# Fox values projected token-major with the weights moving, ahead of a re-ordered sequence of thirty steps

**Profiler page.** One profiled execution on the slowest core, in us unless ns is written; L12 is line 12 of the kernel. 1 busy time (PEld: TensorE's weight loads), 2 busy tenths in 40 slices (PEclk: granted clock), 3 DMA queues, 4 the chain that ended last, 5 costly groups with the idle time before them and its releaser, 6 DMA issues.

```text
span 1789.2 us, 23346 instructions
## 1 busy us (share of the span) xinstructions
PE 1768.6 (99%) x8472; PEld 1437.7 (80%) x8472; DVE 689.3 (39%) x1141; ACT 697.5 (39%) x1120; POOL 798.7 (45%) x368
## 2 busy tenths in 40 slices
PE   9999999999999999999999999999999999999997
PEld 7888888887887777787888888888866888888886
DVE  5222230077867874235352222200775522222002
ACT  5322231165554577784352223221425433222212
POOL 2444444466565433334454444444532444444442
PEclk9999999999999999999999999999999999999998
DMA  5322233322333221112322223322351222322231
GB/s 176 103 94 94 94 100 100 123 84 91 104 115 109 71 71 37 49 49 86 101 94 95 94 94 98 101 94 94 101 142 59 95 94 99 100 94 94 97 103 71
DMA packets 50495, 168.23 MB, mean 94 GB/s; under 512 B 6264, under 2 KB 7032, under 8 KB 50304
## 3 DMA queue, kind: packets, MB, share of 16 engines
q1 hardware_dynamic: 47088, 161.34, 27.5%
q10 hardware_dynamic: 3344, 6.05, 1.1%
HBM read 161.84 MB, written 2.11 MB: 92 GB/s over the span
## 4 chain that ended last, share of the span: by engine, by line
PE 94%; DVE 3%; issue 1%; ACT 1%; DMA 0%; POOL 0%; SPq 0%; DVEq 0%; ACTq 0%; POOLq 0%
PE bank L503 26%; PE bank L505 26%; PE bank L504 26%; PE bank L723 8%; PE bank L768 2%; PE bank L794 2%; PE bank L891 1%; PE bank L785 1%; DVE input_low L1371 0%; DVE tile L1388 0%; DVE bank L1521 0%; PE bank L582 0%; PE bank L774 0%; DVE mem_out_low L1660 0%; ACT tile L1203 0%
## 5 line engine op out<-in xcount | busy, mean ns | idle before, releaser
L436 POOL TENSOR_TENSOR weights_low<-raw_weights,weights_high 128x1024 fp32r<-128x1024 f32 x292 | 705.3, 2418 | 903.4 <-ACT weights_high L990 881.3
L503 PE MATMUL bank<-input_high,weights_high 128*128 128x512 f32 x1424 | 557.6, 392 | 0.4 <-DVE input_low L1371 0.3
L504 PE MATMUL bank<-input_high,weights_low 128*128 128x512 f32 x1424 | 554.5, 389 | 0.0
L505 PE MATMUL bank<-input_low,weights_high 128*128 128x512 f32 x1424 | 554.5, 389 | 0.0
L990 ACT CAST weights_high<-raw_weights 128x1024 fp32r<-128x1024 f32 x294 | 306.3, 1044 | 308.4 <-DMA raw_weights<-weights 290.3
L503 PEld LDWEIGHTS bank<-input_high,weights_high 128*128 128x128 f32 x1424 | 267.8, 188 | 58.9 <-issue 3.5
L505 PEld LDWEIGHTS bank<-input_low,weights_high 128*128 128x128 f32 x1424 | 267.5, 188 | 55.9
L504 PEld LDWEIGHTS bank<-input_high,weights_low 128*128 128x128 f32 x1424 | 267.7, 188 | 55.0 <-issue 0.2
L503 PE MATMUL bank<-hidden_high,weights_high 128*128 (+1 forms) x528 | 205.4, 389 | 0.0
L504 PE MATMUL bank<-hidden_high,weights_low 128*128 (+1 forms) x528 | 205.4, 389 | 0.0
L505 PE MATMUL bank<-hidden_low,weights_high 128*128 (+1 forms) x528 | 205.4, 389 | 0.0
(11 more groups left out here) (243 smaller groups left out, 1843.2 us busy)
## 6 DMA issues: line engine op xcount, KB each, us to landing
raw_weights<-weights SPq DMA_DIRECT2D x294, 512.0 KB, 3.4
out_t<-out_t SPq DMA_DIRECT2D x8, 256.0 KB, 2.1
residual<-x_t SPq DMA_DIRECT2D x6, 256.0 KB, 5.9
glu_stacked<-glu_padded ACTq DMA_DIRECT2D x24, 64.0 KB, 3.9
glu_stacked<-glu_padded SPq DMA_DIRECT2D x24, 64.0 KB, 3.8
mem_in<-mem_t ACTq DMA_DIRECT2D x1, 1024.0 KB, 4.8
tile<-forget_sums ACTq DMA_DIRECT2D x4, 256.0 KB, 3.5
raw_weights<-weights SPq DMA_DIRECT2D x3, 256.0 KB, 5.7
```

Source lines behind the costliest of these rows:

```text
L436: pool.tensor_tensor(wl[:, u % RING, :], raw[:, u % RING, :], wh[:, u % RING, :].bitcast(F32), ALU.subtract).then_inc(low_done, 1)
L503: pe.matmul(out, wh[:, u % RING, w], rh, start=start, stop=False)
L504: pe.matmul(out, wl[:, u % RING, w], rh, start=False, stop=False)
L505: return pe.matmul(out, wh[:, u % RING, w], rl, start=False, stop=stop)
```

**Timings so far.**

| what | value |
|---|---|
| median of the timed runs | 1790.74 us |
| the profiled execution's own time | 1791.0 us |
| its span in the profile | 1789.2 us, mean granted clock 0.995 |
| TensorE matmuls busy | 1768.6 us (99%) |
| VectorE, ScalarE, GpSimd busy | 689.3, 697.5, 798.7 us |
| the in-projection steps in this stage | about 361 to 567 us |
| VectorE busy in 455 to 567 us | 85.8 us of 112 |
| VectorE reciprocal, 512 and 256 columns wide (L1521) | 3.36 and 1.75 us |
| TensorE waits in 350 to 575 us: for the low squares (L636) | 1.7 us in 5 waits |
| the same: for the summed squares (L574) | 0.8 us in 1 wait |

**Task.**

```python
h = h + 0.5 * swiglu(rmsnorm(h, ffn1_norm), ffn1_w_gate, ffn1_w_up, ffn1_w_down)
u = rmsnorm(h, mix_norm)
fq, fk, fv, ff, dq, dk, dv, iq, ik, iw, mq, g = split(u @ w_in)     # fq, fk, fv, dq, iq, mq: 512 wide
fq, fk = rmsnorm(fq per head), rmsnorm(fk per head)
o_a = fox_attention(fq, fk, fv, log_sigmoid(ff + b_forget))
dq, dk = rope(rmsnorm(dq)), rope(rmsnorm(dk));  iq, ik = rope(iq), rope(ik)
o_b = dsa_attention(dq, dk, dv, iq, ik, iw, k_sel=128)
km, vm = split(rmsnorm(mem) @ w_mem_kv)                             # 256 memory tokens
km, mq = rmsnorm(km), rmsnorm(mq);  o_c = memory_attention(mq, km, vm)
h = h + sum(sigmoid(g) * (branches @ w_branch)) @ w_out
h = h + 0.5 * swiglu(rmsnorm(h, ffn2_norm), ...)                    # then the second block
```

**Patch.** The four `fv` steps leave the sequence. Their weights are laid out anew (a unit holds two chunks of 128 input features by all 512 value features) and come first, as four units U_IN to U_IN+3 in which the activations are loaded (128 tokens at a time) and the weights move, so that the values come out token-major in four banks, one for 128 tokens each, and VectorE scales each row by its token's factor straight into `fox_v`. No transposes of `fv` remain. The sum of squares and the spread of the factor are placed inside the third and fourth of these units. The other thirty steps then run one at a time, from `ik` on, in another order: `km, mq, vm, dq` and the like where `fv, km, vm, dq` stood, and `dk, iq` at the end. U_ST is the first unit of the thirty steps; `gate_unit` and the take of VectorE count from it instead of U_IN.

```diff
--- before.py
+++ after.py
@@ -64,15 +64,18 @@
-IN_STEPS = (["ik"] + ["fq"] * 4 + ["fk"] * 4 + ["iq", "mq", "iq", "dq"] + ["fv", "km", "vm", "dq"] * 3
-            + ["fv", "km", "vm", "dk", "mq", "iq", "mq", "mq", "iq"])
+FV_UNITS = 4
+FV_BANKS = (1, 0, 2, 3)
+IN_STEPS = (["ik"] + ["fq"] * 4 + ["fk"] * 4 + ["iq", "mq", "iq", "dq"] + ["km", "mq", "vm", "dq", "km", "iq", "vm", "dq",
+                                                                          "km", "mq", "vm", "dq", "km", "mq", "vm", "dk", "iq"])
 GATES = 3 * DK
-N_GU, N_DN, N_IN, N_BR, N_WO, N_IN2, N_WO2 = 2 * FC, FC, len(IN_STEPS) + GATES, 12, 8, 12, 8
+N_GU, N_DN, N_IN, N_BR, N_WO, N_IN2, N_WO2 = 2 * FC, FC, FV_UNITS + len(IN_STEPS) + GATES, 12, 8, 12, 8
 U_GU1 = 0
 U_DN1 = U_GU1 + N_GU
 U_IN = U_DN1 + N_DN
+U_ST = U_IN + FV_UNITS
 U_BR = U_IN + N_IN
 U_WO = U_BR + N_BR
 U_GU2 = U_WO + N_WO
@@ -283,7 +286,7 @@
         NORM = ("fq", "fk", "dk", "dq", "mq", "km")
         ROPE = ("iq", "ik", "dq", "dk")
-        TURN = ("fv", "vm", "ik", "dk")
+        TURN = ("vm", "ik", "dk")
...
@@ -466,8 +469,10 @@
             pool.wait_ge(sem("squares_totalled"), DK - 1)
             low_parts(DVE_LOWS, U_IN + 2)
             add_squares("mix")
+            for u in range(U_IN + 2, U_ST + 2):
+                low_part(u)
             for j in range(2, len(IN_STEPS) + 2):
-                low_part(U_IN + j)
+                low_part(U_ST + j)
                 m = j - MEM_STEP - 4
                 if 1 <= m < DK:
@@ -629,6 +634,7 @@
                 if k == 1:
                     pe.wait_ge(sem("ones_rounded"), 2)
+                    pe.wait_ge(sem("values_out"), QB)
                 pe.wait_ge(sem("in_square_low"), k)
                 if k > 2:
                     pe.wait_ge(sem("in_normed"), k - 2)
@@ -641,24 +647,24 @@
                 n_steps = len(IN_STEPS)
-                for j in range(2, n_steps + FLUSH):
-                    if j == 2:
-                        pair_start("mix", U_IN, proj[0][:, :], proj[1][:, :])
+                for j in range(n_steps + FLUSH):
                     if j < n_steps:
                         n = tokens(IN_STEPS[j])
+                        if j < 2:
+
+                            pe.wait_ge(sem("values_out"), j + 1)
                         if j >= 3:
                             pe.wait_ge(sem("in_taken"), j - 2)
                         if IN_STEPS[j] == "km" and chunk_of(IN_STEPS, j) == 0:
                             pe.wait_ge(sem("mem_low"), DK)
                         rh, rl = (mem_h, mem_l) if n == MEM else (xh, xl)
-                        project(U_IN + j, proj[j % 3][:, 0:n], rh, rl, U_IN + j + 1, n,
-                                    inside=lambda: spread_factor("mix") if j == 2 else head_sums(j - 2),
-                                    behind=1 if j == 2 or late_sums(j - 2) else None)
+                        project(U_ST + j, proj[j % 3][:, 0:n], rh, rl, U_ST + j + 1, n,
+                                inside=lambda: head_sums(j - 2), behind=1 if late_sums(j - 2) else None)
                     else:
                         fill(FILLS[j - n_steps])
-                    for i in ((0, 1) if j == 2 else (j - 1,)):
-                        if i >= n_steps:
+                    for i in (j - 1,):
+                        if not 0 <= i < n_steps:
                             continue
                         kind, n = IN_STEPS[i], tokens(IN_STEPS[i])
                         if kind in NORM and not late_sums(i):
@@ -737,6 +743,34 @@
                     next(filler, None)
+            def values():
+
+                for i in range(FV_UNITS):
+                    u = U_IN + i
+                    pe.wait_ge(low_done, u + 1)
+                    places = [(k, b) for k in range(2) for b in FV_BANKS]
+                    if i == FV_UNITS - 1:
+                        places = [(k, b) for b in FV_BANKS for k in range(2)]
+                    for n, (k, b) in enumerate(places):
+                        c = 2 * i + k
+                        if c == 0:
+                            pe.wait_ge(sem("residual_added"), added("mix", b))
+                        if n in (0, 1, 4):
+                            pe.wait_ge(sem("input_low"), fed("mix", c))
+                        x, w = slice(b * P, (b + 1) * P), slice(k * BW, (k + 1) * BW)
+                        pe.matmul(bank[b][:, :], xh[:, c, x], wh[:, u % RING, w], start=(c == 0), stop=False)
+                        pe.matmul(bank[b][:, :], xh[:, c, x], wl[:, u % RING, w], start=False, stop=False)
+                        mm = pe.matmul(bank[b][:, :], xl[:, c, x], wh[:, u % RING, w], start=False, stop=(c == DK - 1))
+                        if n == 2 * QB - 1:
+                            mm.then_inc(unit_done, 1)
+                        elif c == DK - 1:
+                            mm.then_inc(sem("values_ready"), 1)
+                        if (i, n) == (2, 3):
+                            sums("mix")
+                        if (i, n) == (3, 1):
+                            spread_factor("mix")
+
+            values()
             stepped(fill)
             def score_operands(n):
@@ -1035,11 +1069,9 @@
                     take_gates(j - n_steps - FLUSH)
                     if j < n_steps:
                         if j == 0:
-                            high(U_IN + 2)
+                            high(U_ST + 2)
                         if j < n_steps - 1:
-                            high(U_IN + j + 3)
-                        if j == 0:
-                            feed_root("mix", bank[4])
+                            high(U_ST + j + 3)
                         kind, n = IN_STEPS[j], tokens(IN_STEPS[j])
                         if kind in NORM:
                             k = upto_step(IN_STEPS, NORM, j)
@@ -1177,6 +1209,9 @@
             down(U_DN1, ((mem_in[:, :, :], "mem_t", "mem_loaded"), (tri[:, :], "triangle", "triangle_loaded")),
                  rotary_tables)
             feed("mix", "mix_norm", U_IN - 1)
+            for u in range(U_IN + 2, U_ST + 2):
+                high(u)
+            feed_root("mix", bank[4])
             stepped()
...
@@ -1475,9 +1510,8 @@
                         k = upto_step(IN_STEPS, TURN, i)
                         dve.wait_ge(sem("in_turned"), k)
                         src = bank[4 + k % 2][:, 0:n].rearrange("p (b f) -> p b f", f=P)
-                        if kind in ("fv", "vm"):
-                            dst = fv if kind == "fv" else vm
-                            dve.tensor_copy(dst[:, :, c * P:(c + 1) * P], src).then_inc(sem("in_turned_out"), 1)
+                        if kind == "vm":
+                            dve.tensor_copy(vm[:, :, c * P:(c + 1) * P], src).then_inc(sem("in_turned_out"), 1)
                         elif kind == "dk":
                             dve.tensor_copy(dv[:, :, :], src[:, :, 0:HD]).then_inc(sem("in_turned_out"), 1)
                         else:
@@ -1590,6 +1624,14 @@
             dve.wait_ge(sem("sine_signed"), P // HD)
             dve.tensor_copy(bd_r[:, :], bd[:, :]).then_inc(sem("ones_rounded"), 1)
             dve.tensor_copy(ones_r[:, :], ones[:, :]).then_inc(sem("ones_rounded"), 1)
+            dve.wait_ge(sem("norm_inverse"), nth("mix"))
+            for n, b in enumerate(FV_BANKS):
+                if n < QB - 1:
+                    dve.wait_ge(sem("values_ready"), n + 1)
+                else:
+                    dve.wait_ge(unit_done, U_ST)
+                dve.tensor_scalar(fv[:, b, :], bank[b][:, :], root[:, 1, b:b + 1], None, ALU.mult
+                                  ).then_inc(sem("values_out"), 1)
             stepped()
@@ -1856,10 +1898,11 @@
     fq, fk, fv, ff, dq, dk, dv, iq, ik, iw, mq, g = np.split(w, np.cumsum(sizes)[:-1], axis=1)
     pad = np.zeros((D, P - HD - 2 * HEADS), w.dtype)
     cols = {"ik": np.concatenate([ik, ff, iw, pad], axis=1), "dk": np.concatenate([dk, dv], axis=1),
-            "iq": iq, "fq": fq, "fk": fk, "fv": fv, "dq": dq, "mq": mq, "km": w_mem[:, :BW], "vm": w_mem[:, BW:]}
+            "iq": iq, "fq": fq, "fk": fk, "dq": dq, "mq": mq, "km": w_mem[:, :BW], "vm": w_mem[:, BW:]}
     units = {k: column_units(x) for k, x in cols.items()}
     steps = [units[k][IN_STEPS[:j].count(k)] for j, k in enumerate(IN_STEPS)]
-    return np.concatenate([np.stack(steps), column_units(g)])
+    values = fv.reshape(FV_UNITS, 2, P, BW).transpose(0, 2, 1, 3).reshape(FV_UNITS, P, 2 * BW)
+    return np.concatenate([values, np.stack(steps), column_units(g)])
 def branch_units(w):
```

More of the change, by code:

```diff
@@ L358, in gate_unit @@
         def gate_unit(g):
-            return U_IN + len(IN_STEPS) + g
+            return U_ST + len(IN_STEPS) + g
         def gates_at(n):
@@ L1467, in stepped @@
                                     dve.wait_ge(sem(f"in_{name}"), upto_step(IN_STEPS, kinds, i))
-                        dve.wait_ge(unit_done, U_IN + j + 1)
+                        dve.wait_ge(unit_done, U_ST + j + 1)
```

**Effect.** Slower: a run takes 0.85% more time than it did.

The changed kernel takes 1805.63 us (median of 4 runs, 1805.55 to 1806.48) against 1790.57 us: ratio 1.0085, 95% interval 1.007 to 1.01, slower by some 15 us. It lies outside the predicted range of 1788 to 1800 us.

The account below looks back on a forecast made before the run. TensorE was taken to bound the stage, busy almost everywhere from 361 to 567 us. With 10 us lost and 4.5 us saved, 5 net, the forecast was 1795 us, range 1788 to 1800.

Parts of the forecast that it names:

- late low squares behind dsa_q and mem_q cost 9 us: Behind full-width mem_q and dsa_q steps: TensorE waits, 4 us from short half-width units plus 5 us from late VectorE takes.
- the cover that half-width units leave too short: Behind full-width mem_q and dsa_q: 2.9 us units against a 3.2 us chain; 0.5 to 0.7 us at six or seven places, 4 us.
- late takes: VectorE's dsa_q take behind rotation and mem_q's 3.36 us reciprocal: 2 to 2.5 us more, twice or three times, 5 us.
- last term: At the sequence's end: dsa_k's reciprocal, rotation and row copy fall into the flush, nearly covered by 48 gate products; 1 us lost.
- only waits cost: Throughout the changed stage: losses were counted as TensorE's waits alone, with no size given for clock or restart.
- the end of the sequence costs 1 us: In the flush: dsa_k, second to last, adds its reciprocal, rotation and row copy, nearly covered by 11 us of gate products; 1 us.
- 4.5 us are saved: In the projection stage: savings from dropped value transposes, the sum-of-squares wait and the first fox_q and fox_k steps; 4.5 us.
- The head and the first norms: At the stage's start: sum-of-squares wait of 1.0 us gone and about 1 us from fox_q and fox_k starting with VectorE idle.
- The 1.0 us wait for the summed squares: At the stage's head: sum products moved into the third unit start about 2.7 us later and wait for nothing; 1.0 us saved.
- the five small waits in the fox_q and fox_k steps: First fox_q and fox_k steps: TensorE's five waits of some 0.5 us for low squares, eased by idle VectorE; about 1 us saved.

**Why the prediction was wrong.**

**The main cause.** VectorE takes banks late, and TensorE waits for the head sums that hang on them. The change moves 22 us of TensorE's work, the four value units, ahead of the other steps, where VectorE has little to do with it, and takes it from between steps whose norms and rotations occupy VectorE. VectorE's work stays (153 us before, 156 after), so behind 440 us it must do 111 us of it instead of 95 in time for which TensorE needs 127. It falls behind where a rotation and a full-width reciprocal (3.36 us) meet in a group with units on the memory, which are half as wide and half as long, takes the next bank 2.0 to 3.4 us after its last product instead of 0.4, and TensorE waits. With only 128 columns of each head sum inverted from the first dsa_q on, the inverse of the others left out and nothing else changed, the kernel took 1793.07 us instead of 1805.63. With the old feature-major values at the head and the new order behind them it took 1809.25 us, so the token-major form is not what costs. How much the place of the value units costs apart from the order of the rest is open: no run has them in token-major form between the other steps.

**That late low squares behind dsa_q and mem_q cost 9 us: right in kind, and in size partly by luck.** The prediction put 4 us on the cover that half-width units leave too short, at six or seven places, and 5 us on late takes. TensorE waited at six places, 0.5, 3.2, 0.3, 1.75, 1.9 and 0.3 us, together 8.0 us; a seventh wait of 0.9 us stands behind dk, which the prediction had in its last term. The three long ones are late takes of VectorE, two of them just as described, the dsa_q before rotated and mem_q's reciprocal in front. Giving the sums more room in TensorE's order, at unchanged work for all engines, brought only 2.6 us (1802.99). The luck: the 1.9 us were so short only because the unit ahead of them ran partly at half clock. With dk two steps earlier that unit ran at full clock, and TensorE waited 3.5 us there.

**That only waits cost: this step failed.** No term stood for the clock or for the restart. After the wait of 3.2 us the next 24 products took 7.9 us from the first to the start of the next unit instead of 5.5, and the two sum products 1.0 instead of 0.6; after the 1.75 us wait a unit took 7.1 instead of 5.5. That is 4.4 us in all. The granted clock was 0.67 in 500 to 509 us and 0.79 in 532 to 540, and the products in the slow part start 0.43 us apart: 1.2 GHz instead of 2.4. The Trainium skill (TensorE: Matmul & The Clock Gate, section "What's actually happening") says that a clock gate between these two levels follows how busy the array has been; the trace agrees, since the distance doubles right behind the idle 3.2 us. Of the 4.4 us the 1.6 behind the second wait only shortened the next wait by as much, as just said; the 2.8 behind the first are a loss of their own: from that head sum to the next one that TensorE waited for 21.1 us passed, against 18.2 with the reciprocals cut short, where the clock stayed at full. Besides, each wait costs some 0.25 us more than its idle time, as the product behind it and its successor start late: some 2 us over eight waits.

**That the end of the sequence costs 1 us: too small, and for the wrong reason.** The wait ahead of the scores was 2.7 us, and the one behind dk 0.9. The prediction blamed dk's norm, rotation and copy in the flush. With dk two steps earlier the wait ahead of the scores was still 2.1 us and the time 1806.27 us: mem_q's reciprocal and the rotation of the last iq fill VectorE instead. With two mem_q at the end and no rotation there it vanished.

**That 4.5 us are saved: too much, by 1.6 us.** The transposes of three value steps cost 0.36 us each from their start to the next product (as 481.08 to 481.44 in the trace before) and those of one 0.53, together 1.6 us, not 2.5: the estimate took the dearest case, where another kind of product followed, for all. The head and the first norms gave 1.3 us instead of 2: the eleventh of the common steps starts at 434.1 us before and at 454.6 after, 20.5 us later, with four units of 5.45 us (21.8) put in front. The 1.0 us wait for the summed squares did go; four of the five small waits in the fox_q and fox_k steps came back, because each cycle of take, squares, root, reciprocal and memory work is 6.55 us against 5.9 us of TensorE's, however idle VectorE was at the start.

**The sum.** From the start of the eleventh step to the first score product the changed kernel takes 127.5 us. The kernel before takes 133.1, of which 21.8 are value units and 1.6 their transposes. So some 17.9 us are lost: 8.9 and 2.7 of waits, 4.4 of clock, and some 2 of slow restarts. Less 1.6 and 1.3 saved, that is the 15.0 us by which the first score product is late. The prediction had 10 lost and 4.5 saved, 5.5 net.

**How much of it is the order's.** Two other orders of the same thirty steps took 1800.96 and 1796.66 us; the second has no half-clock stretch and no final wait. About 9 us of the 15 are thus the chosen order's. Of the remaining 6 us the traces show that VectorE (109 us of work behind 440) is still late there: waits of 2.3, 1.7 and 1.3 us behind its reciprocals and rotations. Whether an order of these thirty steps reaches the old time is open; none was found here that does.

**What to carry to other kernels.**

A step of the bottleneck engine that asks little of the others is worth something where it stands: it is the time in which they catch up. Before moving such steps together, add up the other engines' work in the stretch that is left; here 75% turned into 88%, at unchanged totals, and a row of dependent steps no longer fitted. The share alone does not give the price: another order with nearly the same load cost 6 us instead of 15. And price a wait of several microseconds on TensorE with the half-clock stretch behind it: here 3.2 us of idling cost 6. Where the other engine is late again right behind, the slow stretch only shortens the next wait and costs nothing more.

**What the runs showed of the hardware that was not expected.**

A rotation on VectorE is three operations with two inputs in SBUF, and each costs 0.69 us alone but up to 2.89 us beside GpSimd's subtraction of the low weights. Timeline of the changed kernel, all engines:

```profile
534.62 2.46 POOL L439 TENSOR_TENSOR weights_low<-raw_weights,weights_high 128x1024 fp32r<-128x1024 f32 x1 [0.33 <-ACT weights_high L1024]
```

VectorE's multiplication that started at 534.76 took 2.86 us and ended 0.5 us behind it, while the next operation of the rotation, of the same size, took 0.69. The reciprocal, in place in PSUM, keeps its 3.36 us. The Trainium skill (GPSIMD Engine Reference, its table of specifications) says that GpSimd's SBUF interfaces are shared with VectorE, with contention for instructions with two SBUF inputs; the trace agrees. So the lateness also depends on where GpSimd stands: the same addition into dsa_q took 0.69 or 2.77 us in the kernel before. No run takes this overlap away, so its share of the 15 us is not known.

The clock did not follow the length of the last wait alone. Over the runs told here it fell after each wait of 3.2 us or more, and after some of 1.5, 1.75, 1.9, 2.1 and 2.3 us; it stayed up after others of 1.75, 1.9, 2.3 and 2.7 us. The changed kernel has a wait of 1.75 us with the fall; with dk two steps earlier the same wait of 1.75 us had none.
